# Tokens laid out feature-major by the host, small parameters in one tensor, row-major tokens loaded behind chunk 5

**Profiler page.** The page is one execution under the profiler, slowest core; times in us unless marked ns, Lnnn a source line. Parts: engine busy times, 40 slices in busy tenths (PEclk is TensorE's granted clock), DMA queues, the critical chain, the costliest instruction groups (busy, mean ns, idle before and its releaser), DMA issues.

```text
span 686.0 us, 7404 instructions; the slowest of 8 cores (675.4 to 686.0 us)
## 1 busy us (share of the span) xinstructions
PE 568.1 (83%) x2589; PEld 426.4 (62%) x2589; DVE 533.0 (78%) x600; ACT 407.6 (59%) x529; POOL 170.2 (25%) x152
## 2 busy tenths in 40 slices
PE   5997979988997976787879998777778787867877
PEld 5885856876886755666657865445455454544545
DVE  3788888788659799788875488787878787878886
ACT  3845466242447832556465377675767677766765
POOL 8842745353218346634200000000000000000000
PEclk9999999999999999899976799999999999999999
DMA  8985976443464865567997599999999999999994
GB/s 222 268 250 153 290 243 193 152 154 123 127 216 144 258 207 214 183 188 242 249 333 260 155 307 344 327 332 335 317 328 336 332 324 330 328 330 328 329 327 167
DMA packets 50885, 175.71 MB, mean 256 GB/s; under 512 B 5852, under 2 KB 8240, under 8 KB 50784
## 3 DMA queue, kind: packets, MB, share of 16 engines
q1 hardware_dynamic: 49648, 172.38, 77.7%
q10 hardware_dynamic: 736, 2.65, 1.6%
q0 software_dynamic: 464, 0.21, 0.1%
HBM read 174.94 MB, written 0.28 MB: 255 GB/s over the span
## 4 chain that ended last, share of the span: by engine, by line
DMA 35%; PE 28%; DVE 23%; ACT 8%; issue 5%; POOL 1%; SPq 1%; ACTq 0%; POOLq 0%; DVEq 0%
DMA raw<-in_weights 31%; DVE w_lo L851 10%; DVE h_lo L851 5%; PE main L1208 5%; PE main L1209 4%; PE main L1210 4%; ACT w_hi L546 4%; ACT h_hi L546 2%; DMA raw<-in_w_kv 2%; PE main L1214 2%; DMA buf<-gate_rows 2%; PE main L1215 2%; PE side L1496 1%; DVE buf L1081 1%; PE side L1214 1%
## 5 line engine op out<-in xcount | busy, mean ns | idle before, releaser
L851 DVE TENSOR_TENSOR w_lo<-raw,w_hi 128x1024 fp32r<-128x1024 f32 x198 | 273.5, 1393 | 74.8 <-ACT w_hi L546 72.7
L546 ACT ACTIVATE w_hi<-raw 128x1024 fp32r<-128x1024 f32 x198 | 207.0, 1056 | 64.9 <-DMA raw<-in_weights 52.4
L851 DVE TENSOR_TENSOR h_lo<-raw,h_hi 128x1024 fp32r<-128x1024 f32 x97 | 124.5, 1297 | 30.4 <-ACT h_hi L546 29.8
L546 ACT ACTIVATE h_hi<-raw 128x1024 fp32r<-128x1024 f32 x97 | 101.8, 1056 | 37.8 <-DMA raw<-in_weights 35.9
L1208 PE MATMUL main<-w_hi,h_hi 128*128 128x512 f32 (+1 forms) x220 | 88.8, 404 | 9.9 <-DVE w_lo L851 8.8
L1214 PE MATMUL side<-w_hi,h_own 128*128 128x512 f32 x152 | 68.5, 451 | 21.2 <-DVE w_lo L851 20.6
L1210 PE MATMUL main<-w_hi,h_lo 128*128 128x512 f32 (+1 forms) x220 | 84.1, 382 | 0.0
L1209 PE MATMUL main<-w_lo,h_hi 128*128 128x512 f32 (+1 forms) x220 | 84.0, 382 | 0.0
L1215 PE MATMUL side<-w_lo,h_own 128*128 128x512 f32 x152 | 62.8, 413 | 0.0
L1214 PE MATMUL main<-w_hi,mix 128*128 128x512 f32 x116 | 52.5, 453 | 9.5 <-DVE w_lo L851 9.3
L1214 PEld LDWEIGHTS side<-w_hi,h_own 128*128 128x128 f32 x152 | 30.7, 202 | 47.6 <-DVE w_lo L851 42.4
(11 more groups left out here) (302 smaller groups left out, 858.9 us busy)
## 6 DMA issues: line engine op xcount, KB each, us to landing
raw<-in_weights SPq DMA_DIRECT2D x320, 512.0 KB, 6.7
raw<-in_w_kv SPq DMA_DIRECT2D x8, 272.0 KB, 11.0
buf<-gate_rows ACTq DMA_DIRECT2D x4, 512.0 KB, 7.1
x_sb<-in_x SPq DMA_DIRECT2D x3, 512.0 KB, 8.9
x_sb<-in_x SPq DMA_DIRECT2D x2, 256.0 KB, 3.9
x_sb<-in_x ACTq DMA_DIRECT2D x1, 512.0 KB, 10.4
out<-buf SPq DMA_DIRECT2D x2, 128.0 KB, 1.7
band<-in_mask POOLq DMA_DIRECT2D x1, 128.0 KB, 8.7
```

The source lines that it names most:

```text
L546: act.activation(parts(c)[0], raw_tiles(c), ACT.Copy).then_inc(hi_ready, 1)
L851: dve.tensor_tensor(w_l, raw_tiles(c), w_h.bitcast(F32), ALU.subtract).then_inc(lo_ready, 1)
```

**Timings so far.**

- time, median of 3 (lowest to highest): 688.89 us (688.62 to 688.92)
- span of the profiled execution, slowest core (3): 686.0 us
- spans of the other cores: 675.4 to 682.3 us
- busy: PE / DVE / ACT / POOL: 568.1 / 533.0 / 407.6 / 170.2 us
- bytes moved, mean rate: 175.71 MB, 256 GB/s
- chain that ended last: DMA 35%, PE 28%, DVE 23%, ACT 8%, issue 5%
- `x_sb` pieces: KB each, issue to landing: three of 512 KB, 8.9 us; two of 256 KB, 3.9 us
- `w_kv` chunks: KB each, issue to landing: eight of 272 KB, 11.0 us
- `weights` chunks: KB each, issue to landing: 320 of 512 KB, 6.7 us

**Reference program.**

```python
def hybrid_layer(x, ...):                       # x: 1 x 256 x 2048, float32
    h = rms_norm(x, norm1_g)                    # x * rsqrt(mean(x*x) + EPS) * g
    proj = jnp.einsum('bsd,de->bse', h, w_in)   # columns: conv gates, attention q/k/v, DeltaNet q/k/v/z, gates
    ...
    yc = rms_norm(short_conv_mixer(cb, cc, cx, conv_w), conv_out_g)          # conv of 3 taps, gated
    ya = rms_norm(sliding_window_attention(aq, ak, av, q_norm_g, k_norm_g, attn_sinks), attn_out_g)
    qkv = jax.nn.silu(causal_depthwise_conv(jnp.concatenate([gq, gk, gv], axis=-1), gdn_conv_w))
    o = gated_delta_rule(q_d, k_d, v_d, gb, ga, gdn_A_log, gdn_dt_bias)      # 64-token chunks, 8 heads of 128
    yg = rms_norm(o, gdn_norm_g) * jax.nn.silu(gz)
    x = x + jnp.einsum('bse,ed->bsd', jnp.concatenate([yc, ya, yg], axis=-1), w_out)
    h2 = rms_norm(x, norm2_g)
    hid = jnp.square(jax.nn.relu(jnp.einsum('bsd,df->bsf', h2, w_up)))
    return x + jnp.einsum('bsf,fd->bsd', hid, w_down)
```

**Modification.** The host also hands over the tokens feature-major (`x_t`, four pieces of 512 KB) and all small parameters as columns in one tensor (`cols`, 128 x 175). `x_t` is loaded into the four scratch tiles `buf`, one piece ahead of every second chunk of `w_kv`, and ScalarE and VectorE make `h_hi` and `h_lo` from it directly, two of 16 tiles per chunk. The transposes of tokens and parameters on TensorE go, and so do the small parameter transfers. The row-major tokens are still needed, for the squares and the residual; their four pieces of 512 KB are issued ahead of chunks 6 to 9. The side work of block "kv" (`A_KV` and what hangs on it) moves three chunks later, while the blocks and the DeltaNet steps keep their chunk numbers.

```diff
--- before.py
+++ after.py
...
@@ -102,7 +99,9 @@
     def down_at(f):
         return up_at(f + 1) + CPB if f < FB - 1 else CHUNKS - NHB * CPG
 
-    A_KV = CPB + 1
+    KV_LATE = 3
+    X_ROWS = KV_LATE + 2
+    A_KV = CPB + 1 + KV_LATE
     A_Q = CPB * (AT_AQ + 1)
     LEVELS = 7
 
@@ -203,12 +202,11 @@
         eps_col = sb("eps_col", [P, 1])
         q_scale = sb("q_scale", [P, 1])
 
-        rows_a = half[0][0:96, 0:P]
-        rows_b = half[0][0:56, P:2 * P]
-        rows_n = half[0][0:KT, 2 * P:3 * P]
-        cols_a = sb("cols_a", [P, 96])
-        cols_b = sb("cols_b", [P, 56])
-        heads_bc = sb("heads_bc", [P, 3, HG])
+        cols_sb = sb("cols_sb", [P, cols.shape[1]])
+        n_b, n_a = 3 * KT - KT + 23, 4 * 3 * HG * DG // P
+        cols_b = cols_sb[:, 0:n_b]
+        cols_a = cols_sb[:, n_b:n_b + n_a]
+        heads_bc = cols_sb[:, n_b + n_a:n_b + n_a + 3 * HG].rearrange("p (i h) -> p i h", i=3)
         sink = sb("sink", [P, KV, 2])
         ss = sb("ss", [P, MT, NCB])
         ssum = sb("ssum", [P, MT])
@@ -313,12 +308,12 @@
         probs = tiles(flat(fm_a[:]), 2)
         probs_t = half[4][:].rearrange("p (k r a q) -> p k r a q", k=MT, r=2, a=2)
 
-        def turn_ps(j):
-            return (side_ps(0), pair_ps(1), side_ps(1), side_ps(0))[j]
+        def x_turned(k):
+            return buf[k // CT][:, (k % CT) * S:(k % CT + 1) * S]
 
         def turn_block_at(b):
             if b == AT_KV:
-                return after(b) + 3
+                return after(b) + 3 + KV_LATE
             return after(b) + (1 if b < AT_CC else 0)
 
         def x1_slot(n):
@@ -396,13 +391,12 @@
         @block.sync
         def _(sp):
             for c in range(CHUNKS):
-                if c == 0:
-                    for m in range(MT):
-                        sp.dma_start(x_sb[:, m, 0:NB], x_dram[:, m, 0:NB]).then_inc(
-                            x_first_tile if m == 0 else x_loaded[0], 16)
-                elif c < NCB:
-                    sp.dma_start(x_sb[:, :, c * NB:(c + 1) * NB],
-                                 x_dram[:, :, c * NB:(c + 1) * NB]).then_inc(x_loaded[c], 16)
+                if c % 2 == 0 and c < CPB:
+                    sp.dma_start(buf[c // 2][:], x_t[c // 2]).then_inc(xt_loaded[c // 2], 16)
+                n = c - RING
+                if 0 <= n < NCB:
+                    sp.dma_start(x_sb[:, :, n * NB:(n + 1) * NB],
+                                 x_dram[:, :, n * NB:(n + 1) * NB]).then_inc(x_loaded[n], 16)
                 if c >= RING:
 
                     sp.wait_ge(*split_done(c - RING))
@@ -437,17 +431,6 @@
             step(pool.memset(ident[:], 1.0))
             where(ident[:], 0, [[-1, P]], 1, 0.0, ALU.is_equal)
             step(pool.memset(eps_col[:], EPS))
-            for row, v in ((N2, norm2_g), (CO, conv_out_g), (AO, attn_out_g), (GN, gdn_norm_g)):
-                n = v.shape[1] // P
-                pool.dma_start(rows_b[row:row + n, :], v.rearrange("o (t n) -> (o t) n", n=P)).then_inc(rows_loaded, 16)
-            pool.dma_start(rows_b[CW:CW + 3 * CT, :],
-                           conv_w.rearrange("o k (t n) -> (o k t) n", n=P)).then_inc(rows_loaded, 16)
-            for row, v in ((QG, q_norm_g), (KG, k_norm_g)):
-                for j in range(2):
-                    pool.dma_start(rows_b[row:row + 1, j * DA:(j + 1) * DA], v).then_inc(rows_loaded, 16)
-            pool.dma_start(rows_a, gdn_conv_w.rearrange("o k (t n) -> (o k t) n", n=P)).then_inc(convw_loaded, 16)
-            for i, v in enumerate((gdn_A_log, gdn_dt_bias, attn_sinks)):
-                pool.dma_start(heads_bc[:, i], v[0].partition_broadcast(P)).then_inc(heads_loaded, 16)
             pool.dma_start(band[:], mask).then_inc(mask_loaded, 16)
             step(pool.memset(q_scale[:], -0.5 * log(DG)))
             step(pool.memset(ones[:], 1.0))
@@ -552,22 +535,17 @@
                 act.activation(tmp, tmp, ACT.Exp, scale=-0.5, bias=bias).then_inc(out_sem, 1)
 
             def square(n):
-                act.wait_ge(x_loaded[n] if n else x_first_tile, 16)
+                act.wait_ge(x_loaded[n], 16)
                 if n > 0:
                     act.wait_ge(ss_act, n)
                 act.activation(flat(fm_a[:]), x_sb[:, 0, n * NB:(n + 1) * NB],
                                ACT.Square, accum_out=ss[:, 0, n:n + 1]).then_inc(ss_act, 1)
 
-            def piece(j):
-                ps = turn_ps(j)
-                for t in range(CT):
-                    k = CT * j + t
-                    if t % KPC == 0:
-                        act.wait_ge(h_turned, k // KPC + 1)
-                    g = N1 + k
-                    last = act.activation(h_hi[:, k], ps[:, t * S:(t + 1) * S], ACT.Copy, scale=cols_b[:, g:g + 1])
-                    if t % KPC == KPC - 1:
-                        last.then_inc(h_hi_ready, 1)
+            def piece(c):
+                act.wait_ge(xt_loaded[KPC * c // CT], 16)
+                for k in range(KPC * c, KPC * (c + 1)):
+                    last = act.activation(h_hi[:, k], x_turned(k), ACT.Copy, scale=cols_b[:, N1 + k:N1 + k + 1])
+                last.then_inc(h_hi_ready, 1)
 
             def mixed(first, src, gain, waited, value):
                 act.wait_ge(waited, value)
@@ -603,10 +581,10 @@
 
             def side_work(c):
                 for b in range(NBLK):
-                    if c == after(b):
+                    if c == after(b) + (KV_LATE if b == AT_KV else 0):
                         copy_block(b)
 
-                if c == after(AT_KV):
+                if c == after(AT_KV) + KV_LATE:
                     act.wait_ge(blk_copied, AT_KV + 1)
                     act.activation(key_squares, keys_tok[:, :, :, 0:DA], ACT.Square).then_inc(att_sq, 1)
                 if c == A_KV + 1:
@@ -808,22 +785,21 @@
                 if s == 29:
                     inverse_root(side[:, 2, 0:OW], buf[2][:, 0:OW], 1.0 / DG, gdn_osum, i + 1, gdn_oln, gdn_ors)
 
-            act.dma_start(rows_n, norm1_g.rearrange("o (t n) -> (o t) n", n=P)).then_inc(norm1_loaded, 16)
+            act.dma_start(cols_sb[:], cols).then_inc(cols_loaded, 16)
             act.preload_act_table_set(LN_EXP)
-            hi_of(0)
-            act.wait_ge(cols_ready, 1)
-            for j in range(2):
-                piece(j)
-                hi_of(j + 1)
+            act.wait_ge(cols_loaded, 16)
+            for c in range(AHEAD):
+                piece(c)
+                hi_of(c)
             act.wait_ge(const_step, 3)
             for c in range(CHUNKS):
+                if c < CPB - AHEAD:
+                    piece(c + AHEAD)
                 if c < CPB or c >= EARLY:
                     hi_of(c + AHEAD)
-                if c < NCB - 2:
-                    piece(c + 2)
-                if 2 <= c < NCB + 2:
-                    square(c - 2)
-                if c == NCB + 3:
+                if X_ROWS <= c < X_ROWS + NCB:
+                    square(c - X_ROWS)
+                if c == X_ROWS + NCB + 1:
                     act.wait_ge(ssum_ready, 1)
                     act.activation(rstd[:], ssum[:], ACT.Ln, scale=1.0 / D, bias=eps_col[:, 0:1]).then_inc(rstd_ln, 1)
                     act.wait_ge(rstd_ln, 1)
@@ -858,17 +834,12 @@
                 dve.tensor_tensor_reduce(half[2][:], cols, cols, 1.0, 0.0,
                                          ALU.mult, ALU.add, ss[:, 1, n:n + 1]).then_inc(ss_dve, 1)
 
-            def piece(j):
-                ps = turn_ps(j)
-                for t in range(CT):
-                    k = CT * j + t
-                    if t % KPC == 0:
-                        dve.wait_ge(h_hi_ready, k // KPC + 1)
-                    g = N1 + k
-                    last = dve.scalar_tensor_tensor(h_lo[:, k], ps[:, t * S:(t + 1) * S], cols_b[:, g:g + 1],
+            def piece(c):
+                dve.wait_ge(h_hi_ready, c + 1)
+                for k in range(KPC * c, KPC * (c + 1)):
+                    last = dve.scalar_tensor_tensor(h_lo[:, k], x_turned(k), cols_b[:, N1 + k:N1 + k + 1],
                                                     h_hi[:, k].bitcast(F32), ALU.mult, ALU.subtract)
-                    if t % KPC == KPC - 1:
-                        last.then_inc(h_lo_ready, 1)
+                last.then_inc(h_lo_ready, 1)
 
             def mixed(order, first, src, gain):
                 dve.wait_ge(mix_hi_ready, order + 1)
@@ -917,10 +888,11 @@
                         dve.tensor_tensor(hid[:, f % 2, :, OWN:P], hid_full[:, f % 2],
                                           hid[:, f % 2, :, 0:OWN].bitcast(F32), ALU.subtract).then_inc(hid_lo, 1)
 
-                if c == 7:
-                    dve.wait_ge(cols_turned, 3)
-                    dve.tensor_copy(cols_b[:, 0:NROWS_B], side[:, 3, 0:NROWS_B]).then_inc(cols_ready, 1)
-                    dve.tensor_copy(cols_a[:], side[:, 3, P:P + 96]).then_inc(cols_ready, 1)
+                if c == CPB:
+                    dve.wait_ge(const_step, 2)
```

(93 more changed lines are left out.)

**Predicted.** Transfers and the two splitting engines were taken to bound the start, TensorE from chunk 10 on. Gains of 1.2 us at the start and 2.3 us from the gate chain, together 3.5 us, gave 685.4 us, range 682.0 to 689.0.

**Outcome.** New time over old: 1.0062, so slower.

| | kernel before | changed kernel |
|---|---|---|
| time, median of 20 | 688.65 us | 691.68 us |
| ratio, 95% interval | | 1.0062 (1.0039 to 1.0084) |
| span of the profiled execution, slowest core | 686.0 us (core 3) | 689.9 us (core 2) |
| bytes moved | 175.71 MB | 177.80 MB |

The changed kernel is 0.6% slower, about 4.3 us, where 3.5 us faster was forecast. Ratios are taken from undisturbed executions alone, so they need not equal the quotient of two medians.

What follows compares the result with a forecast made beforehand.

Steps and rivals of the forecast that it cites:

- 1.2 us left over at the start: Second block, chunk 9: split at 30.7 us, its matmuls started near 31.9 us before, so 1.2 us of the gain remain.
- 2.3 us from the moved side work: TensorE's w_lo waits near 60 us: gate chain three chunks later meets a long block, half or more of 4.0 us back.
- the transposes were worth about 5.4 us of the start: First chunks on TensorE: token transposes of 4.9 us and some 0.5 us of parameter transposes go, 5.4 us saved.
- the landing times of chunks 7, 8 and 9: Start, weight transfers: by bytes at 283 GB/s, chunk 7 lands near 21 us, chunk 8 near 24.7, chunk 9 at 28.4.
- 7.4 us for 2.1 MB: Row-major tokens ahead of chunks 6 to 9: four pieces of 0.52 MB, 1.85 us each at 283 GB/s.
- a lead or lag at the second block carries through: From chunk 10 on TensorE is the limit again, so a lead carries through; the stage from 400 us only shifts.
- The other side: Slower, chance 0.10: 2.1 MB come slower with eight cores loading, second block starves 7.4 us against 5.4 saved, third stalls: 691 us.

**Why the prediction was wrong.**

The main cause of the loss is 2.1 MB of row-major tokens, issued ahead of chunks 6 to 9 of the weights while the DMA engines were already busy. With only these bytes added, the kernel before took 1.0081 of its time (1.0051 to 1.011); with seven eighths of them taken out, the changed kernel went from 1.0062 to 0.9978 (0.9944 to 1.0012). A step-by-step account of the 4.3 us, by the ratios: the feature-major tokens and packed columns with an eighth of the row pieces took 4.1 us off, moving the side work of block "kv" three chunks later put 2.6 us on, and the other seven eighths of the row pieces put 5.8 us on. The middle term is not clear of the noise (0.994 and 0.9978 have overlapping intervals).

The forecast was a sum of two gains: 1.2 us left over at the start, and 2.3 us from the moved side work. Both terms missed; the first is the step that the runs settle. Blocks are counted from "kv" as the first, and times at a block are the mean over the cores of the moment when its copy out of PSUM begins.

- **That the transposes were worth about 5.4 us of the start: right in direction, too large.** With most of the row pieces gone and the side work in place the second block was copied 3.5 us earlier than before, and that kernel took 0.994 (0.9905 to 0.9976), 4.1 us less. With the side work moved as well it was 4.9 us earlier. Feature-major tokens and packed columns are a gain by themselves.
- **The step that failed: the landing times of chunks 7, 8 and 9.** They were worked out as the bytes at or ahead of the chunk over 283 GB/s, counted from about 2 us: 21, 24.7 and 28.4 us. Measured on the slowest core: 25.7, 30.3 and 34.8 us. Two things were off. The rate came from one window of one core of the kernel before; on the slowest core of the changed kernel it was 255 GB/s from 2 us until chunk 8 landed. And the sum took transfers to land one after another: chunk 8 had 6.4 MB at or ahead of it on the queue of weights and tokens and 0.2 MB on others, yet about 7.2 MB had moved when it landed, so bytes issued behind it had shared the engines. The Trainium skill, DMA: Bandwidth & Descriptors, section "Two DMAs through the same engine are not ordered", says that nothing orders transfers across the 16 engines. The trace agrees by these 0.6 MB. At 255 GB/s the 6.6 MB alone would have landed near 28.0 us (an estimate from these figures), so the bytes behind account for the last 2.2 us.
- **So the 1.2 us of gain kept at the start was really 1.8 us lost.** The forecast had let 7.4 us for 2.1 MB (3.5 us per MB), close to what was measured: the 1.8 MB taken out were worth 6.7 us at the second block (3.7 us per MB), and the 2.1 MB added to the kernel before 5.7 us (2.7 per MB). What was wrong is the slack, the part of this that was to be hidden behind matmuls. With most of the row pieces gone, ScalarE still waited 0.5 and 1.3 us for the bytes of chunks 8 and 9 (core 2): they came just in time, and nothing that was added ahead of them could hide.
- **That a lead or lag at the second block carries through: right where nothing else changed.** With the 2.1 MB added to the kernel before, the lag was 5.7 us at the second block, 5.6 at the fourth, 5.7 at the last projection block. In the changed kernel it was not so: 1.8, 4.4 and 5.0 us.
- **That the moved side work (the gate chain of block "kv") would give 2.3 us back: wrong in its sign within the trace.** The waits of TensorE for w_lo near 60 us did shrink, from 4.0 to 1.9 us, but the third block took 17.3 us, against 16.9 before, and the fourth 25.1 against 22.9. On the slowest core the chain reaches GpSimd behind its split of chunk 31 (that split ends at 89.2 us, the decay rows at 95.4 us), and ScalarE waits 6.8 us for them, where it waited 1.8 before; TensorE waits 2.7 us at the fifth block, where it was 1.3. With the shift alone the kernel before was 2.8 us late at the fourth block but took 1.0009 (0.9978 to 1.004), so this is a second cost that the runs neither prove nor exclude in the time.
- **The other side was named with the right first step, and its size was partly luck.** It said that the second block starves for the whole 7.4 us against 5.4 saved and that the third block stalls too: 691 us. Measured 691.7. The starving is there, 6.7 us against 4.9 saved. The third block lost only 0.4 us; most of the rest of the lag, 2.2 us, came in the fourth, which that path did not name. It was given a chance of one in ten, because the byte sum above seemed to rule it out.

TensorE's clock is not the cause on the slowest core. Its granted clock was 0.50 from 24 to 30 us, the level of 1.2 GHz, after 3.3 us of idle time before chunk 6, and matmuls of 272 columns came 0.23 us apart instead of 0.12. But the half-speed matmuls of chunk 8 end near 37.0 us, and the low part of chunk 9 is ready only at 37.15 us: they filled a wait for bytes. Core 0 was granted 1.00 from 20 to 40 us and still had idle TensorE, 6.16 and 8.31 us busy of ten. On some cores the clock did add a little to the wait for bytes: on core 5 the low part of chunk 9 was ready at 32.39 us and its matmuls began at 33.69, behind chunk 8's at half speed; on core 6 it was 31.90 and 32.60.

**What to carry to other kernels.**

A layout made by the host saves transposes but may cost a second copy of the input; where the start of a kernel is filling its buffers (here DMA busy 0.94 to 0.98 from 10 to 40 us), each added MB cost 2.7 to 3.2 us of the run by the two pairs of kernels, in full. The DMA had room later (0.42 to 0.48 busy from 120 to 200 us, by core), but a later load was not tried here, and the row scale needs these tokens by the first copy out of PSUM. Do the sum for the chunk whose wait ends last, with the rate of the slowest core and with bytes issued behind it counted in part. When a chain of side work is moved to later chunks, look in which order every engine then meets it, GpSimd too.

**What the runs showed of the hardware.**

- A transfer's latency grew with what was in flight around it, not only ahead of it: 16.0 us for a 512 KB chunk issued at 14.21 us, where the median is 6.6. When it landed 7.2 MB had moved, 0.6 MB more than were at or ahead of it.
- Early rates differ by core within one execution: 234 GB/s on core 3 and 291 on core 6 over the first 30 us of the changed kernel. The Trainium skill, HBM Reference, section "Specifications (TRN2)", gives about 358 GB/s per core with both cores of a domain streaming; over the first 30 us no core came near that here. From 20 to 30 us cores 0 and 5 reached 341 and core 3 had 236, and from 400 us on core 2 held 320.
- A wait taken away on ScalarE came back on TensorE in the next block: with ScalarE's wait for the decay rows set three chunks later, TensorE waited 3.0 us for w_lo made by GpSimd (cores 0 and 2).
